# Down weights by column quarters, and the last down unit of each layer in two transfers

## What was changed

The columns of a down unit are split once more: a row of a unit now lies as (half of the 512 columns, expert, half of the hidden width, 256 columns), so the first half of each row holds the first 256 columns of all four experts. `down` reads it through `down_view`. The last unit of each layer is loaded by two transfers of 1 MB, the second with a semaphore of its own. Its product, ScalarE's copy and the row sums run for 256 columns at a time, first one quarter of the 1024 columns and then the other. The squares wait for the changed counts.

```diff
@@ load_again
+                if k == EXPERT_UNITS - 1:
+                    for half in range(2):
+                        x = slice(half * UNIT // 2, (half + 1) * UNIT // 2)
+                        sp.dma_start(dst[:, x], src[:, x]).then_inc(last_quarter_in if half else early_in[n], 16)
+                else:
+                    sp.dma_start(dst, src).then_inc(early_in[n], 16)
@@ tensor
+            def down_view(unit):
+
+                return unit.rearrange("p (h e c x) -> p e c h x", h=2, e=QUAD, c=2)
...
-                    w = unit_memory(base, number, buffer, loads).rearrange("p (e c x) -> p e c x", e=QUAD, c=2)
+                    w = down_view(unit_memory(base, number, buffer, loads))
...
+            def last_quarter(E, units, n):
+
+                q = QUADS - 1
+                number, buffer, loads = units[1]
+                w = down_view(unit_memory(None, number, buffer, loads))
+                if n:
+                    pe.wait_ge(last_quarter_in, LOADED * (lay + 1))
+                x = slice(n * S, n * S + S)
+                for c in range(2):
+                    for e in range(QUAD):
+                        mm = pe.matmul(bank[1][32 * e:32 * e + 32, x], turned[:, 2 + c, 32 * e:32 * e + 32], w[:, e, c, n],
+                                       start=(c == 0), stop=(c == 1), tile_position=(0, 32 * e))
+                    if n == 0 and c == 0:
+                        pe.wait_ge(E["m_down"], q * 2 + 1)
+                        pe.sem_inc(freed(units[0][1]), 1)
+                mm.then_inc(E["m_down"], 1)
+
+            def add_last_quarter(E, odd, t, n):
+
+                q = QUADS - 1
+                pe.wait_ge(E["yv_ready"], q + n + 1)
+                x = slice(n * S, n * S + S)
+                pe.matmul(sums(t, 1)[:, x], turned[:, 4 * odd + t], yy[:, 512 + n * S:512 + n * S + S],
+                          start=False, stop=True, skip_group_check=True).then_inc(E["m_scatter"], 1)
@@ last_down_and_scatter
-                down(E, q, base, units, halves=(1,))
-                add_rows(E, q, q % 2, 0, 1, True)
-                add_rows(E, q, q % 2, 1, 1, True)
+                for n in range(2):
+                    last_quarter(E, units, n)
+                    for t in range(T):
+                        add_last_quarter(E, q % 2, t, n)
...
-                pe.wait_ge(E["m_down"], q * 2 + 2)
+                pe.wait_ge(E["m_down"], q * 2 + 3)
@@ scalar
-                            act.wait_ge(EXPERTS[of]["m_scatter"], 4 * (QUADS - 1) + (2 * n + t + 1))
+                            act.wait_ge(EXPERTS[of]["m_scatter"], 4 * (QUADS - 1) + (4 * n + t + 1))
...
-                def second_outputs(E, q):
-
-                    act.wait_ge(E["m_down"], q * 2 + 2)
-                    act.activation(yy[:, 512:1024], bank[1][:, :], ACT.Copy).then_inc(E["yv_ready"], 1)
+                def last_outputs(E):
+
+                    q = QUADS - 1
+                    for n in range(2):
+                        x = slice(n * S, n * S + S)
+                        act.wait_ge(E["m_down"], q * 2 + n + 2)
+                        act.activation(yy[:, 512 + n * S:512 + n * S + S], bank[1][:, x], ACT.Copy).then_inc(E["yv_ready"], 1)
@@ pack_expert_units
-    x = a["expert_w_down"].reshape(L, nq, QUAD, 2, P, 2, 512).transpose(0, 1, 5, 4, 2, 3, 6)
+    x = a["expert_w_down"].reshape(L, nq, QUAD, 2, P, 2, 2, S).transpose(0, 1, 5, 4, 6, 2, 3, 7)
```

More of the change, by code:

```diff
@@ L413, in hybrid_trunk @@
         early_free = sem("early_free")
+        last_quarter_in = sem("last_quarter_in")
         memT_in = [sem(f"memT_in{n}") for n in range(2)]
@@ L508, in load_again @@
                 dst, src = expert_unit(lay, k, early[n])
-                sp.dma_start(dst, src).then_inc(early_in[n], 16)
+                if k == EXPERT_UNITS - 1:
[4 more added lines that the diff above has]
+                    sp.dma_start(dst, src).then_inc(early_in[n], 16)
             def quads_units(base, lay, quads):
@@ L1552, in _ @@
                     if q + 1 == QUADS:
-                        second_outputs(E, q)
+                        last_outputs(E)
                     if q + 1 == DRAIN:
```

## The computation

```python
def hier_moe(h, wg, bg, we, be, w_gate, w_up, w_down):
    ...
    combine = jnp.einsum('tk,tke->te', w_top, jax.nn.one_hot(expert_ids, N_EXPERTS, dtype=jnp.float32))
    y = jnp.zeros((B_ * S_, D), jnp.float32)
    for e in range(N_EXPERTS):
        hid = jax.nn.silu(t @ w_gate[e]) * (t @ w_up[e])
        y = y + combine[:, e:e + 1] * (hid @ w_down[e]).astype(jnp.float32)
    return y.reshape(B_, S_, D).astype(h.dtype)
```

## The kernel as it stood

| what | value |
|---|---|
| runs | 917.08, 915.44, 916.43 us; median 916.43 |
| profiled execution, span | 913.8 us |
| TensorE matmuls | 848.8 us busy, 93% |
| weight loads | 562.1 us |
| VectorE, ScalarE | 287.2 and 170.6 us |
| transfers | 272.67 MB, mean 298 GB/s over the span |

### Its profile

One profiled execution on the slowest core, in us unless ns is written; L12 is line 12 of the kernel. 1 busy time (PEld: TensorE's weight loads), 2 busy tenths in 40 slices (PEclk: granted clock), 3 DMA queues, 4 the chain that ended last, 5 costly groups with the idle time before them and its releaser, 6 DMA issues.

```text
span 913.8 us, 12046 instructions
## 1 busy us (share of the span) xinstructions
PE 848.8 (93%) x5156; PEld 562.1 (62%) x5156; DVE 287.2 (31%) x589; ACT 170.6 (19%) x395; POOL 14.5 (2%) x21
## 2 busy tenths in 40 slices
PE   7999999999999999879889999999999999777785
PEld 6888886679665466525546887766975644332431
DVE  2427577133253111001103666723123521110101
ACT  2201135412131000000013112442121200000003
POOL 0500000000000000000000000000000000000000
PEclk9999999999999999999999999999999999988999
DMA  9943355274649999999998344408664999999994
GB/s 355 386 184 104 138 185 185 71 306 164 273 176 396 424 426 431 424 426 426 427 427 338 154 161 184 186 1 311 265 276 184 361 428 427 426 426 430 423 427 194
DMA packets 23927, 272.67 MB, mean 298 GB/s; under 512 B 3008, under 2 KB 3392, under 8 KB 5952
## 3 DMA queue, kind: packets, MB, share of 16 engines
q1 hardware_dynamic: 22576, 270.50, 72.4%
q10 hardware_dynamic: 1296, 1.37, 0.5%
HBM read 270.81 MB, written 1.05 MB: 298 GB/s over the span
## 4 chain that ended last, share of the span: by engine, by line
PE 74%; DMA 18%; DVE 3%; ACT 2%; another core or an unknown queue 1%; issue 1%; PEld 1%; SPq 1%; DVEq 0%; PEldq 0%; ACTq 0%
PE bank L618 16%; DMA early<-in_expert_units 13%; PE bank L694 11%; PE bank L741 8%; PE bank L1053 6%; PE bank L775 4%; DMA ring<-in_expert_units 4%; PE bank L787 4%; PE bank L720 4%; PE bank L680 3%; PE bank L672 2%; PE bank L1083 2%; PE bank L1064 2%; PE bank L871 2%; PE bank L639 1%
## 5 line engine op out<-in xcount | busy, mean ns | idle before, releaser
L618 PE MATMUL bank<-uT,ring 128*128 128x256 f32 x480 | 107.0, 381 | 0.8 <-DVE uT L1622 0.8
L618 PEld LDWEIGHTS bank<-uT,ring 128*128 128x128 f32 x480 | 90.3, 190 | 14.1 <-DVE uT L1622 1.0
L741 PE MATMUL bank<-ring,xT 128*32 128x512 f32 x560 | 69.5, 635 | 21.2 <-DMA ring<-in_expert_units 21.2
L741 PE MATMUL bank<-early,xT 128*32 128x512 f32 x464 | 58.9, 648 | 15.3 <-DMA early<-in_expert_units 15.3
L787 PE MATMUL bank<-yy,states 128*128 128x512 f32 x128 | 62.2, 614 | 2.8 <-ACT yy L1530 1.4
L2086 DVE TENSOR_TENSOR hid<-hid,bank 128x256 f32<-128x256 f32 x16 | 6.7, 421 | 169.5 <-ACT hid L1515 169.5
L741 PEld LDWEIGHTS bank<-ring,xT 128*32 128x32 f32 x560 | 17.8, 114 | 67.7 <-issue 46.3
L1053 PEld LDWEIGHTS bank<-uT,ring 128*128 128x128 f32 x512 | 57.8, 192 | 1.1 <-DVE uT L1622 0.5
L1053 PE MATMUL bank<-uT,ring 128*128 128x128 f32 x512 | 57.8, 275 | 0.0
L694 PE MATMUL bank<-ring,early 128*128 128x512 f32 x128 | 56.6, 592 | 0.0
L694 PE MATMUL bank<-ring,uT 128*128 128x512 f32 x128 | 55.9, 592 | 0.0
(11 more groups left out here) (311 smaller groups left out, 1021.4 us busy)
## 6 DMA issues: line engine op xcount, KB each, us to landing
ring<-in_expert_units SPq DMA_DIRECT2D x51, 2048.0 KB, 26.6
early<-in_expert_units SPq DMA_DIRECT2D x43, 2048.0 KB, 31.0
ring<-in_fixed_units SPq DMA_DIRECT2D x16, 2048.0 KB, 8.3
ring<-in_fixed_units SPq DMA_DIRECT2D x25, 1024.0 KB, 21.3
early<-in_expert_units SPq DMA_DIRECT2D x4, 1024.0 KB, 10.2
ring<-in_fixed_units SPq DMA_DIRECT2D x4, 512.0 KB, 4.3
ring<-in_fixed_units SPq DMA_DIRECT2D x2, 768.0 KB, 4.2
early<-in_mem_turned SPq DMA_DIRECT2D x2, 512.0 KB, 5.5
```

Of the source, the lines that this page charges most:

```text
L618: mm = pe.matmul(o[row0:row0 + m], w[:, c, c0:c0 + m], rhs[:, c], start=(c == 0), stop=(c == chunks - 1))
L741: mm = pe.matmul(bank[2][32 * e:32 * e + 32, :], xT[:, 2 * n + c, 32 * e:32 * e + 32], w[:, e, :, c], start=(n == 0 and c == 0), stop=(n = ...
```

## Measured

The kernel needs nearly the same time, 0.16% more.

Against runs of the kernel before on the same chips, the change gives 918.2 us median over 22 runs where the kernel before gave 916.88 over 22, a ratio of **1.0016, with a 95% interval from 1.0009 to 1.0022**. On 916.9 us that is 1.5 us more, between 0.8 and 2.0. It is a small loss: the interval leaves out no change, and the ratio stays under the 0.2% that the prediction took as its bound, on the slow side, as its likeliest reading had it.

The account below looks back on a forecast made before the run. TensorE, busy 93% of the span, bounds it, though layer 1's expert stream paces TensorE from 731 us. Layer 0's 0.69 + layer 1's 0.78 = +1.47; 916.43 + 1.47 = 917.9 us, range 915.7 to 919.6.

Parts of the forecast that it names:

- the 0.2% that the prediction took as its bound: Whole kernel: about 0.2%, 1.83 us, is what a measurement can tell from no change.
- the signs that it named for being wrong: Second quarter waiting for its half; groups over 0.24 us apart; TensorE waiting at second transposes; layer 1's stretch not starting later.
- Layer 0, +0.69: End of layer 0: two serial quarters take 5.16 us against 4.47 before, +0.69 us on TensorE.
- It passes to the end: Layer 1's expert stream starts and ends 0.69 us later, so all of layer 0's loss reaches the end.
- The absorbed rival: Start of layer 1's stream: a transfer, not TensorE, sets it, so +0.78 alone stands, 917.2 us; chance 0.09.
- Layer 1, +0.78: End of layer 1: squares behind both copies on ScalarE, the fourth at 907.13 instead of 906.35, +0.78 us.
- The transfers and the order cost nothing: Last unit's two transfers and weights read as two runs: zero cost, no wait for the second half.
- The cover of 0.33 us in layer 0: Layer 0's second transposes: normalised rows, done 1.69 us later, are still ready 0.33 us before TensorE reaches them.
- The norm chain rival: End of layer 0: longer hand-overs make TensorE wait at second transposes; some +2.2 us, 918.6; chance 0.16.
- The weight loads of narrow groups: Eight quarter-product groups per layer: loads no longer hidden, 0.11 us each, 1.76 us more, 919.7; chance 0.08.
- The late landing: Layer 1's last unit lands after 904, so layer 1 gains 1.6 us: 915.5, or 914.8; chance 0.07.
- The 2.6 us around the span: Whole kernel: run median 916.43 us lies 2.6 us above the profiled 913.8; sum made on span, added to median.

Follow-up runs that it names:

- squares_first: The changed kernel with, in the last quad, the squares of the first 512 columns ahead of the two quarter copies on ScalarE; ratio to the kernel before 1.0013.
- halves_only: The changed kernel's two transfers and weight order, but one whole product, copy and row sums behind both waits; ratio to the kernel before 1.0000.
- interleaved: As ahead, with the first quarter's product moved ahead of the row sums of the first 512 columns; 914.53 us, ratio to the kernel before 0.9974.
- pad: The changed kernel with two more ScalarE copies of 512 columns ahead of layer 1's first squares; ratio to the kernel before 1.0022.
- ahead: The changed kernel with both quarter products issued before the row sums, the second into bank 0; ratio to the kernel before 0.9977.
- late_quarters: The changed kernel with an extra unread 1 MB transfer between the halves of layer 1's last unit; 919.44 us, ratio to the kernel before 1.0031.
- late_whole: The kernel before, with the new weight order and an extra unread 1 MB transfer ahead of layer 1's last unit; 921.25 us, ratio 1.0046.
- interleaved_one: As interleaved, but with the last unit in one transfer; ratio to the kernel before 1.0028.

## Review

### Why the prediction was right

The kernel came out at +1.5 us by its ratio, and the working gave +1.47. That the two agree to a tenth is partly luck, since the interval reaches from 0.8 to 2.0 and the medians alone differ by 1.3; what bears the working out is the trace, where A and C grew by 0.71 + 0.80 = 1.51 us, and none of the signs that it named for being wrong came. Point by point:

- **Layer 0, +0.69.** Measured +0.71 (A). The parts: product to copy, 484.07 - 482.93 in the timeline = 1.14 against 1.13; copy to row sums 484.51 - 484.07 = 0.44 against 0.44; row sums to the next product 485.57 - 484.51 = 1.06 against 1.05, and 488.11 - 487.14 = 0.97 to the value unit, as taken. ScalarE's fourth square came at 489.30, or 489.08 without the 0.22 us by which the changed kernel entered this stretch later (478.38 against 478.16); 489.07 was forecast.
- **It passes to the end.** S shows it directly: the loads at 720.05 came at 721.00, 0.73 us later against layer 0's first down product. B has it at the end of the stream. The absorbed rival falls. The whole times alone would not have settled it.
- **Layer 1, +0.78.** Measured +0.80 (C). That ScalarE's order, with the squares behind both copies, sets it is shown by squares_first; the row sums come only 0.24 us behind, and with that order changed 0.56 of the 0.80 would still stand. The start of the first quarter as TensorE comes free is there: 901.91 + 1.92 = 903.83, no wait for data.
- **The transfers and the order cost nothing.** halves_only shows it. The first half was taken to be in 2.4 us before the second; interleaved shows it 2.36 us after the start of the unit before, which comes to the same.
- **The cover of 0.33 us in layer 0.** The second token tile is scaled at 492.87 + 1.41 = 494.28 and reached at 493.72 + 0.87 = 494.59 (eight transposes) in the changed kernel: 0.31 us. The norm chain rival falls, and pad shows how near it was.
- **The weight loads of narrow groups.** 16 of these matmuls take 1.07 us and 32 in a row, in ahead, 1.93: four groups more in 0.86, 0.215 each, as taken, with the 16 loads of a product (0.59) inside its 1.07. The nearest rows had it right. The rule of the Trainium skill (TensorE: Matmul & The Clock Gate, "The mechanism"; the prediction names the section that follows it), that a weight load overlaps running matmuls only where the row group differs, is not what this trace shows: the four tiles share a row group and differ in columns, and their loads overlap running matmuls all the same. The measurement decides.
- **The late landing.** No measured sign of it in the changed kernel. Built on purpose, it turned layer 1's loss into a win, as its price said in sign. The size was 2.8 us instead of 1.6; 1.48 of it is the slower product behind the wait, for which the price had no term.
- **The 2.6 us around the span.** Where the time and the span of one execution are both on record they are 1.7 to 3.0 us apart, 1.9 at the median, so the 2.6 compared two executions. The sum is made of differences and does not use it.

What the prediction did not see is that the loss was avoidable by one moved loop. It wrote that the second product does not run under the first copy, which is true of the changed kernel, and took this as given.

### What to carry to other kernels

Cutting a serial chain of product, copy and product in two paid here when the second half's product was issued under the first half's copy (here into another bank). Otherwise each cut added one fixed round (here 0.7 us) that streams nothing, and only a late landing made up for it, as late_quarters shows. Before a last load is split, see how long the consumer really waits for it: here 0.25 us, and the second transfer gave 0.23 until the order on TensorE was built around it. And look at what stands behind the cut copies on their engine: work that used to run under the last product can end up behind it.

### What was not expected of the hardware

After 2.72 us without a matmul (late_whole) the next product ran at the lower of TensorE's two clock levels, 3.40 us instead of 1.92, and turned a delay of 2.5 us into 3.9. In the changed kernel's own profile it happened after a wait of 1.41 us, and in interleaved_one's after one of 1.38; waits of 1.39 to 1.43 us at the same place passed without it in the other profiles (1.39 before, 1.43 in squares_first). The prediction's sum held no term for it. A wait near the end may cost more than its length, and a single profile can hold 1.7 us that the change has nothing to do with.
